# Order of weight transfers in a 32-expert feed-forward: the step from "down one expert early" to "in order of use" at expert 18 instead of 30

## The edit

`load_pairs` gets a constant `AHEAD = 8`. In both versions the order begins gu 1, dn 2, gu 2, dn 3, gu 3, ... (gu: gate/up of an expert, dn: down). Before, this goes on to gu 28, dn 29, gu 29, and then gu 30, dn 30, gu 31, dn 31. After, it goes on to gu 16, dn 17, gu 17, and then gu 18, dn 18, gu 19, dn 19, ... gu 31, dn 31. The waits of each transfer are the same, and the programs of the other engines are unchanged.

```diff
@@ -39,6 +39,7 @@
 TOPK = 4
 F = 1024
 S = 64
+AHEAD = 8
 KAPPA = math.exp(-0.5)
 LEVELS = 7
 
@@ -409,16 +410,17 @@
                     load_dn(sp, e, q, hf)
 
             def load_pairs(base):
-                with sp.Fori(0, E // 2 - 2) as i:
-                    next_gu(base + i * 2, i * 2 + 1)
+                next_gu(base, 1)
+                with sp.Fori(0, AHEAD) as i:
                     next_dn(base + i * 2, i * 2 + 2, 0)
                     next_gu(base + i * 2 + 1, i * 2 + 2)
                     next_dn(base + i * 2 + 1, i * 2 + 3, 1)
-                next_gu(base + (E - 4), E - 3)
-                next_gu(base + (E - 3), E - 2)
-                next_dn(base + (E - 4), E - 2, 0)
-                next_gu(base + (E - 2), E - 1)
-                next_dn(base + (E - 3), E - 1, 1)
+                    next_gu(base + i * 2 + 2, i * 2 + 3)
+                with sp.Fori(AHEAD + 1, E // 2) as i:
+                    next_gu(base + i * 2 - 1, i * 2)
+                    next_dn(base + i * 2 - 2, i * 2, 0)
+                    next_gu(base + i * 2, i * 2 + 1)
+                    next_dn(base + i * 2 - 1, i * 2 + 1, 1)
 
             load_pairs(0)
             sp.wait_ge(s["flag"], 1)
```

## The program it belongs to

```python
def expert_block(args):
    idx, g, e = args
    xb = tok_pad[idx]
    gu = xb @ p['w_gu'][e] + p['b_gu'][e]          # 1024 x 2048, 8 MB
    x_glu, x_lin = gu[:, :D_FF], gu[:, D_FF:]
    x_glu = jnp.minimum(x_glu, SWIGLU_LIMIT)
    x_lin = jnp.clip(x_lin, -SWIGLU_LIMIT, SWIGLU_LIMIT)
    act = x_glu * jax.nn.sigmoid(SWIGLU_ALPHA * x_glu) * (x_lin + 1.0)
    out = act @ p['w_down'][e] + p['b_down'][e]    # 1024 x 1024, 4 MB
    return out.astype(jnp.float32) * g[:, None]
```

## Where the time went without the edit

| | us |
|---|---|
| median of three runs | 1307.38 |
| profiled execution, its time | 1305.15 |
| its span | 1303.4 |
| TensorE busy | 1183.1 (91%) |
| VectorE / ScalarE / GpSimd busy | 450.8 / 203.6 / 139.2 |
| chain that ended last: DMA | 50% |
| chain that ended last: TensorE | 37% |
| chain that ended last: VectorE | 8% |
| gate/up transfers, each 2 MB, issue to landing | 25.1 (x128) |
| down transfers, each 2 MB, issue to landing | 22.2 and 21.8 (x32 each) |

### Its profile

One profiled execution on the slowest core, in us unless ns is written; L12 is line 12 of the kernel. 1 busy time (PEld: TensorE's weight loads), 2 busy tenths in 40 slices (PEclk: granted clock), 3 DMA queues, 4 the chain that ended last, 5 costly groups with the idle time before them and its releaser, 6 DMA issues.

```text
span 1303.4 us, 15613 instructions
## 1 busy us (share of the span) xinstructions
PE 1183.1 (91%) x6048; PEld 562.8 (43%) x6048; DVE 450.8 (35%) x940; ACT 203.6 (16%) x410; POOL 139.2 (11%) x191
## 2 busy tenths in 40 slices
PE   5999989988999999999998889999998989999996
PEld 2886776776443333332333233333333233333332
DVE  0698888866341213212121212212121212212123
ACT  2411231322221110111101010111101010110102
POOL 1103746743000000000000000000000000000001
PEclk8999999999999999999999999999999999999998
DMA  9902263112889999999999999999999999999992
GB/s 359 374 7 74 109 251 130 51 80 72 347 353 428 426 430 429 428 426 430 429 428 426 430 429 428 426 430 428 429 426 430 428 429 426 429 429 428 427 429 116
DMA packets 41963, 452.54 MB, mean 347 GB/s; under 512 B 5288, under 2 KB 5560, under 8 KB 14280
## 3 DMA queue, kind: packets, MB, share of 16 engines
q1 hardware_dynamic: 41136, 451.17, 82.6%
q0 software_dynamic: 480, 0.80, 0.2%
q10 hardware_dynamic: 312, 0.11, 0.0%
HBM read 450.76 MB, written 1.31 MB: 347 GB/s over the span
## 4 chain that ended last, share of the span: by engine, by line
DMA 50%; PE 37%; DVE 8%; issue 2%; POOL 1%; ACT 1%; SPq 0%; DVEq 0%; POOLq 0%; ACTq 0%
DMA ring<-in_w_gu 49%; PE bank L495 15%; PE bank L612 4%; PE bank L529 4%; PE bank L667 2%; PE bank L794 2%; DMA ring<-in_ada_w 2%; DVE front L1383 2%; DVE ring L1515 1%; PE bank L467 1%; PE bank L714 1%; DVE ring L1523 1%; PE bank L457 1%; PE bank L734 1%; PE bank L488 1%
## 5 line engine op out<-in xcount | busy, mean ns | idle before, releaser
L495 PE MATMUL bank<-ring,front 128*64 128x512 f32 x2048 | 458.2, 597 | 55.2 <-DMA ring<-in_w_gu 55.2
L495 PEld LDWEIGHTS bank<-ring,front 128*64 128x64 f32 x2048 | 138.8, 137 | 372.4 <-issue 261.4
L1279 DVE TENSOR_SCALAR front<-bank 128x512 f32<-128x512 f32 x32 | 22.1, 692 | 523.0 <-PE bank L495 523.0
L529 PE MATMUL bank<-front 128*64 128x512 f32 x512 | 114.3, 599 | 7.9 <-ACT front L917 7.9
L529 PE MATMUL bank<-ring,front 128*64 128x512 f32 x512 | 113.4, 595 | 5.2 <-ACT front L917 5.2
L1238 POOL TENSOR_TENSOR front<-front 128x512 f32<-128x512 f32 x4 | 5.4, 1376 | 937.9 <-DVE front L1271 937.9
L909 ACT ACTIVATE front<-front 128x512 f32<-128x512 f32 x32 | 20.1, 630 | 529.5 <-DVE front L1279 529.5
L1302 DVE COPY front<-bank 64x512 f32<-64x512 f32 x32 | 21.9, 684 | 166.1 <-PE bank L529 166.1
L529 PEld LDWEIGHTS bank<-front 128*64 128x64 f32 x512 | 35.6, 138 | 76.5 <-issue 64.6
L529 PEld LDWEIGHTS bank<-ring,front 128*64 128x64 f32 x512 | 36.4, 137 | 71.9 <-issue 71.4
L467 PE MATMUL bank<-front 128*128 128x512 f32 x136 | 62.9, 605 | 0.9 <-DVE front L1302 0.9
(11 more groups left out here) (261 smaller groups left out, 1152.8 us busy)
## 6 DMA issues: line engine op xcount, KB each, us to landing
ring<-in_w_gu SPq DMA_DIRECT2D x128, 2048.0 KB, 25.1
ring<-in_w_down SPq DMA_DIRECT2D x32, 2048.0 KB, 22.2
front<-in_w_down SPq DMA_DIRECT2D x32, 2048.0 KB, 21.8
ring<-in_ada_w SPq DMA_DIRECT2D x24, 1024.0 KB, 11.4
ring<-in_w_in SPq DMA_DIRECT2D x5, 2048.0 KB, 20.2
ring<-in_w_out SPq DMA_DIRECT2D x1, 4096.0 KB, 13.4
front<-in_x SPq DMA_DIRECT2D x2, 1024.0 KB, 5.2
front<-in_lora SPq DMA_DIRECT2D x2, 768.0 KB, 26.1
```

Source lines behind the costliest of these rows:

```text
L495: last = pe.matmul(ps[r][64 * hf:64 * hf + 64, :], xT[:, k, S * q:S * q + S], wgu[:, k, r * F + hf * 512:r * F + hf * 512 + 512], start=Fa ...
L529: last = pe.matmul(ps[2][64 * c:64 * c + 64, :], actT[:, m, 64 * hf:64 * hf + 64], wdn[q][hf][:, m, c * 512:(c + 1) * 512], start=(k == 0) ...
```

## Timing with the edit

Change in run time: -0.35%.

| | us |
|---|---|
| kernel before, median of 16 runs | 1306.51 |
| changed kernel, median of 16 runs | 1299.98 |
| ratio of changed to before | 0.9965, 95% interval 0.995 to 0.998 |

The changed kernel is faster by 0.2 to 0.5%. Two executions stand far off and are left out of the ratio, one of the kernel before of 2455.74 us and the profiled one of the changed kernel, of 6872.3 us with matmuls 3.5 to 5 times as long as before (gate/up 3012 ns in place of 597), for a cause that was not found.

The account below looks back on a forecast made before the run. Weight transfers bound the kernel from about expert 4 to 29 and, after the change, at the end; expert 31's gate/up product ends 5.3 us earlier (1272.8 against 1278.1), so 1307.4 - 5.3 = 1302.1 us, 8 in 10 between 1300.7 and 1304.0.

Parts of the forecast that it names:

- The head start is used up after about four experts: From expert 18: TensorE gains only 2.7 us an expert on the transfers, using up 9.8 us; then transfers bind again.
- The rival: Last 14 experts: transfers run dry 1 us each, waiting for freed gate/up blocks; end 1316 us; slower by over 0.2%: 0.03.
- the 25 us behind (activation, down product, sums, store) move up whole: After expert 31's gate/up product: down lands near 1278.9, second half needed near 1281, so this stretch ends 5.3 us earlier.

Follow-up runs that it names:

- a second comparison: The changed kernel run again with no edit, for its trace, against the kernel before on the same chip: median 1298.5 us against 1305.58, ratio 0.9942.

## Looking back

### Why the prediction was right or wrong

**What binds.** The prediction said that the weight transfers bound the kernel from about expert 4 to 29 at 29.37 us an expert, while TensorE needs 26.6, and that the same bytes in another order leave the landing of the last ones where it was. That held, with the first long wait at expert 5: behind the step the traces show 29.38 us from expert to expert and 428 to 429 GB/s. Counted from the end of TensorE's first long wait for gate/up (near 515 us), the last block of gate/up of expert 31 landed after 754.0 us before and 753.8 with the change, and the last transfer of all after 763.8 and 763.5.

**The cause.** "The step" is the expert from which gate/up of an expert is loaded ahead of its own down weights, in order of use, where before it down came one expert early. It gives gate/up a head start of 4 MB (9.8 us). In the old order it was made at expert 30, only two experts before the end. TensorE gains 2.7 us an expert on the transfers and could not use it all: gate/up of expert 31 had landed at 1269.2 us, some 5.5 us before TensorE came to its last block (1264.22 + 3/4 x 13.91 = 1274.65). With the step at expert 18 TensorE waits for that last block again and ends the product one block (3.7 us) behind its landing. The prediction put this at 5.3 us; the traces show 5.4 (762.93 us behind the first long wait before, 757.49 and 757.61 after). Moving the step alone shows that this is the cause: at expert 28 and at expert 10 the product ends after 757.54 and 757.71 us, so how many experts run in order of use does not matter once the head start is used up; with no step at all it ends after 767.35, 4.4 us later than before, since that block then is the last one to land.

**The head start is used up after about four experts.** This held: it lasted experts 18, 19 and 20, and TensorE waited again at 21.

**The rival.** That the transfers might run dry for 1 us an expert behind the step, since down is no longer loaded an expert ahead, did not come: the DMA share is 1.01 in each stretch from 850 to 1260 us.

**The step that failed** is that "the 25 us behind (activation, down product, sums, store) move up whole". This stretch, from the end of the last gate/up product to the end of the span, is not of one length. It took 24.0 to 24.1 us where TensorE's granted clock stayed at 1.00 (down product 7.11 us) and 25.3 to 26.8 where it fell to 0.50 in the pause behind that product (down product 8.05 to 9.70 us). The clock fell in both traces of the kernel before and in the one without a step, and in one of four with the step at 28, 18 or 10; in that one, of the changed kernel, the stretch was 25.4 us as before. The prediction carried the low clock of the one trace it had over to the new time as if it were fixed.

**The size.** The forecast was 1302.1 us, 5.3 under 1307.4, a ratio of 0.9959, with a range from 1300.7 to 1304.0. The 16 runs of either kernel have medians 6.5 us apart (1306.51 and 1299.98), and a second comparison 7.1 (1305.58 and 1298.5); the ratios are 0.9965 (0.995 to 0.998) and 0.9942 (0.9921 to 0.9964). The median 1299.98 lies 2.1 us below the forecast and 0.7 below the range: 0.9 us because the kernel before has a median of 1306.51 in the 16 runs and not the 1307.38 of the three runs that the forecast went by, and 1.2 because the medians are further apart than 5.3. The ratio 0.9965 puts 1307.38 at 1302.8, inside the range, but that it comes so near the forecast is in part luck: five of the 15 changed executions behind it took 1303.3 to 1310.8 us at a lower mean clock, which no step of the prediction has, and the other ten took 1298.7 to 1300.5, all below the range. The clock at the end, 1.3 us where it changes, could make up the gap between 5.4 and 6.5 us, but not all of that between 5.4 and 7.1; what makes it up was not shown.

### What to carry to other kernels

Where a stream of transfers binds up to the end, its order decides how much work is left when the last byte has landed: put what has the least work behind it last (here the down weights, and not gate/up), and ask of each buffer when its user really needs it. A reordering like this one gives a head start of fixed size; count how many rounds the consumer takes to use it up (here 9.8 us at 2.7 a round, four experts) and make it no later than that before the end. Earlier was neither better nor worse here: with the step at expert 10, 18 or 28 of 32 the last gate/up product ended at the same time within some 0.2 us (757.49 to 757.71 us behind the first long wait).

### What was not expected of the hardware

In the pause of TensorE behind its last long run of matmuls (idle gaps of 0.4 and 1.4 us in 4.4 us) the granted clock fell to 0.50, that is from 2.4 to 1.2 GHz, in some executions and not in others, of one and the same kernel too: the changed kernel's last down product took 7.11 us in one trace and 8.27 in another. The idle gaps do not tell the two apart, as the trace in which the clock stayed at 1.00 has the same ones (0.43 and 1.36 us). The two traces are from different chips, so a difference between chips is not ruled out for this pair. Without a step the clock stayed at 0.50 for about 7 us, and the product took 9.70.
